# A PSUM bank moves from attention scores to the products beside them

## The chip, the cores and the metric

The kernel runs on all 8 cores of one Trainium2 chip. Each core has five engines with queues of their own: TensorE (PE, matmuls, with its weight loads as PEld), VectorE (DVE), ScalarE (ACT), GpSimd (POOL) and SyncE (SP). They meet through semaphores alone. TensorE writes only to PSUM, which has eight banks; a bank takes one product of 128 x 512 fp32 values. The metric is the device time in microseconds of the slowest core.

## What is computed

One step of a two-layer encoder on prompt frames and a few new sample frames. Layer 0 mixes tokens by windowed attention, layer 1 by a gated MLP; both have a squared-ReLU feed-forward part and a gated embedding. Cut to what matters:

```python
n = rms_norm(h, g_mix[i])
if i % N_MIXERS == 0:
    qkv = n @ w_qkv                       # 16 query heads, 4 key/value heads of 64
    q, k = rms_norm(q, q_g), rms_norm(k, k_g)
    s = einsum(q, k) * HEAD_DIM ** -0.5 - alibi_slopes * dist
    e = jnp.exp(s - m)
    probs = e / (jnp.sum(e) + jnp.exp(sink - m))
    y = (probs @ v) @ w_o
else:
    y, vr = gmlp_mixer(...)               # gelu, norm of v, 8 spatial groups, w_out
h = h + y
n = rms_norm(h, g_ffn[i])
h = h + jnp.square(jax.nn.relu(n @ ffn_w1[i])) @ ffn_w2[i]
gate = jax.nn.sigmoid(rms_norm(h, g_ple[i]) @ ple_w_gate[i])
h = h + gate * (p[i] @ ple_w_proj[i])
```

## The kernel before

Each core has half of one prompt (2048 frames) and 128 sample frames. The features lie on the partitions, the tokens on the columns. The work is done in two passes: pass 0 takes 1024 prompt frames in two groups of 512 columns (groups 0 and 1), pass 1 the other 1024 and the 128 sample frames (group 2). A tile is 128 tokens.

**The order.** A Python list, ORDER, names every step of both passes. Each engine's program walks through the same list and issues what falls to it, so every engine's queue has the same order of steps. `stage_order` makes the list. Where attention runs beside other work it merges two lists by their costs in columns: the projections of the attended tokens of group 0 (`wo`, L1153), then the first half of the feed-forward part for group 0 (`w1`, L1163), beside the attention of the later tiles.

**The steps that the change touches**, with their lines: a score step `sc` is a matmul that brings the bias (L1075) and four that add keys times queries (L1083), for two heads; `ss` is the same for the sample frames (L1106, with L1110 or L1115). ACT takes their exponentials (L1386) and so empties the bank. `pv` (L1097) and `spv` (L1128) multiply by the values, DVE divides by the sums (L1503, L1505, L1507). `tr` (L1139) transposes a tile, DVE copies it (L1513). `wo` is added to h by DVE (L1530); ACT then makes a scaled copy of h (step `cp`, L1327) and its square (step `sq`, L1259). `w1` goes through ReLU on ACT (L1393) and is squared by DVE (L1546). The q and k projections (`qp`, `kp`, L1048) are squared by ACT, summed over a head by PE (L1055) and scaled by DVE, which empties their bank (L1483; L1487 and L1492 for k); the v projections (`vp`, L1063) are copied by ACT (L1367). DVE makes the normed input of all these (L1462).

**The banks.** `tabulate` walks through ORDER once and gives every step that needs a bank the next one of a list. The helper `take` keeps a counter for each list, and the list itself is its name:

```python
    def take(key, banks, name=None):
        name = name or tuple(banks)
        i = ring.get(name, 0)
        ring[name] = i + 1
        b = banks[i % len(banks)]
```

Bank 3 has the small sums, 6 and 7 have `pv`, `spv`, `tr` and the projections `wo` of groups 1 and 2. In the q, k, v stretch, group 0 goes round banks 0, 1, 2, 6, 7, groups 1 (and in pass 0 the halo) round 0, 1, 2 (`pool`), and group 2 round 0, 1. Scores of tiles 0 to 3 go round 4 and 5, those of tiles 4 to 7 and of the sample frames round 4, 5 and 2, and `wo` and `w1` of group 0 in layer 0 round 0 and 1. Before PE writes to a bank, it waits until the last user of that bank has been emptied (semaphores `evicted0` to `evicted7`). PE, like every engine, stands still at such a wait with all that is queued behind.

Of the kernel before, what the change touches and what calls it, by code (L numbers as in the profile page):

```python
# [520 lines left out]
def tabulate():  # L521
# [15 lines left out]
    pool = None  # L537
# [4 lines left out]
    for s in ORDER:  # L542
# [45 lines left out]
        elif k == "ap":  # L588
            AP.mark(s)
            user[2 if s[3] == "h" else s[3], False] = s  # L590
        elif k in ("kp", "qp"):
            if s[4] == 0:
                take(s[:4], [0, 1, 2, 6, 7] if s[2] == 0 else [0, 1] if s[2] == 2 else pool)
            else:
                hb = ("hb",) + s[:4]
                SQ.mark(hb)
                nring += 1
                RING[hb] = nring
                RINGREL[nring] = hb
        elif k == "hb":  # L600
            take(s, [3])
            STAT.mark(s)
            RH.mark(s)
            AD.mark(s)
            ADREL[AD.n] = ("job", s[1:])
        elif k == "vp":
            take(s, [0, 1, 2, 6, 7] if s[2] == 0 else [0, 1] if s[2] == 2 else pool)
            if st == NST - 1 and s[2] != "h" and s[3] >= TPS - 1:
                NV.mark(s)
        elif k == "sc":  # L610
            take(s, [4, 5] if s[2] < 4 else [4, 5, 2])
            PU[s] = (pu // 2 % 4, pu % 2)
            PUREL[s] = holder.get(PU[s])
            holder[PU[s]] = ("pv",) + s[1:4]
            pu += 1
        elif k in ("pv", "spv"):
            take(s, [6, 7])
        elif k == "tr":
            take(s, [6, 7])
        elif k == "ss":  # L620
            take(s, [4, 5, 2])
            if s[3]:
                PU[s] = (pu // 2 % 4, pu % 2)
                PUREL[s] = holder.get(PU[s])
                holder[PU[s]] = ("spv", st, s[2])
                pu += 1
            else:
                PUREL[s] = ("spv", st, s[2] - 2) if s[2] >= 2 else None
        elif k == "wo":
            if s[4] == 0:  # L630
                take(s[:4], [6, 7] if s[2] else [0, 1])
        elif k == "w1":
            if s[2]:
                pool = [0, 1, 2, 6, 7] + [5]
            take(s, pool if s[2] or s[4] else [0, 1])
            AD.mark(s)
            HID.mark(s)
            ADREL[AD.n] = ("hid", s)
        elif k == "w2":
            take(s, pool)  # L640
            H.mark(s)
            user[s[4], False] = s
        elif k == "pg":
            take(s, pool)
            AD.mark(s)
            ADREL[AD.n] = ("h", ("pa",) + s[1:])
        elif k == "sg":
            if s[3]:
                SG.mark(s)
        elif k == "pp":  # L650
            take(s, pool)
        elif k == "pa":
            H.mark(s)
        elif k == "vv":
            take(s, pool)
            SSQ.mark(s)
        elif k == "rv":
            for t in rv_tiles(s):
                RVD.mark((st, t))
                if t == TPS:  # L660
                    for j in range(8):
                        VG.mark(j)
                GN.mark((st, t))
            RVA.mark(s + ("ln",))
            RVA.mark(s + ("exp",))
        elif k == "uu":
            take(s, pool)
            US.mark(s)
        elif k == "sp":
            take(s, pool)  # L670
            PR.mark(s)
        elif k == "wx":
            take(s, pool)
# [1258 lines left out]
```

## Time and profile before

| what | value |
|---|---|
| median of 3 runs | 2015.65 us (2014.02 to 2016.72) |
| the profiled execution | 2014.72 us, span of its slowest core 2013.1 us |
| spans of the eight cores | 2008.5 to 2013.1 us |
| PE busy | 1934.8 us, 96% of the span |
| DVE, ACT, POOL busy | 43%, 38%, 15% |
| attention beside projections and products | 116.3 to 170 us and 1057 to 1170 us |
| q, k and v projections of pass 1 | to about 1050 us |

The profile is that of core 1 unless a row names another. A timeline row has the start in us, the duration in us, the engine, the line of the kernel, the operation and its shapes, and in brackets the idle time before it with what ended that. "x4" merges four instructions that follow each other; a row of a timeline can be cut to the part of such a series that falls into the window asked for.

### The profile page before, as it was taken

To read this page: it belongs to the slowest core of one execution; us is meant where nothing else is said; L and a number is where in the kernel's file an instruction comes from. 1 tells how busy PE (TensorE), PEld (TensorE's weight loads), DVE (VectorE), ACT (ScalarE), POOL (GpSimd) and SP (SyncE) were. 2 spreads that over 40 slices of the span, in tenths; PEclk is the share of its full clock that TensorE was granted. 3 is DMA by queue.
4 is the path that set the end of the run, shared out by engine and by line. 5 is a ranking of instruction groups with operands and counts; after the bars stand their busy time and mean duration, and the time that the engine had idled before them with its cause. 6 is when DMAs were issued, how large, how long until landed. Compare 5 with 4: busy or idle time off the path is not lost.

```text
span 2013.0 us, 34892 instructions; the slowest of 8 cores (2008.5 to 2013.1 us)
## 1 busy us (share of the span) xinstructions
PE 1934.8 (96%) x11764; PEld 997.0 (50%) x11764; DVE 869.8 (43%) x1732; ACT 758.3 (38%) x1541; POOL 299.7 (15%) x353
## 2 busy tenths in 40 slices
PE   6899999999999999998889999999999999999998
PEld 2554444446554444443455455545555545555544
DVE  2554421385562233117454443127756621343226
ACT  4774421263332333114676442115543322332113
POOL 2111102230001200113302110113100012000110
PEclk9899999999999999999999999999999999999999
DMA  8715573344434543428732455321653324434312
GB/s 190 131 28 100 99 126 65 57 74 79 79 65 74 100 79 69 84 53 219 122 59 39 80 99 106 63 48 34 121 111 64 64 53 79 84 63 72 66 22 95
DMA packets 40435, 166.78 MB, mean 83 GB/s; under 512 B 6328, under 2 KB 10936, under 8 KB 28728
## 3 DMA queue, kind: packets, MB, share of 16 engines
q0 software_dynamic: 23936, 137.44, 39.6%
q1 hardware_dynamic: 16328, 27.12, 4.4%
q8 instruction: 100, 1.64, 0.3%
q14 instruction: 71, 0.58, 0.1%
HBM read 290.96 MB, written 11.80 MB: 150 GB/s over the span
## 4 chain that ended last, share of the span: by engine, by line
PE 87%; DVE 5%; issue 3%; ACT 3%; DMA 1%; POOL 0%; DVEq 0%; SPq 0%; ACTq 0%; POOLq 0%
PE pb L1163 23%; PE pb L1174 23%; PE pb L1243 9%; PE pb L1221 8%; PE pb L1213 8%; PE pb L1199 4%; PE pb L1048 3%; PE pb L1153 3%; DVE nT L1462 1%; PE pb L1083 1%; PE pb L1075 1%; PE pb L1232 1%; DVE ad L1584 1%; PE pb L1185 1%; PE pb L1097 1%
## 5 line engine op out<-in xcount | busy, mean ns | idle before, releaser
L1163 PE MATMUL pb<-nT,wr 128*128 128x512 bf16 (+1 forms) x2560 | 480.5, 347 | 2.5 <-ACT rstd L1334 1.8
L1174 PE MATMUL pb<-arena,wr 128*128 128x512 bf16 (+1 forms) x2560 | 471.9, 347 | 0.0
L1174 PEld LDWEIGHTS pb<-arena,wr 128*128 128x128 bf16 x2560 | 229.1, 98 | 241.6
L1163 PEld LDWEIGHTS pb<-nT,wr 128*128 128x128 bf16 x2560 | 227.9, 98 | 238.7 <-issue 3.2
L1546 DVE TENSOR_TENSOR arena<-ad 128x512 bf16<-128x512 f32 x320 | 198.8, 639 | 302.8 <-ACT ad L1393 302.8
L1393 ACT ACTIVATE ad<-pb 128x512 f32<-128x512 f32 x320 | 163.5, 531 | 280.7 <-PE pb L1163 279.3
L1327 ACT ACTIVATE nT<-hT,cn_t 128x512 bf16<-128x512 f32 (+1 forms) x144 | 92.3, 647 | 351.6 <-DVE hT L1557 176.0
L1555 DVE TENSOR_TENSOR tp<-pb,rstd 128x512 f32<-128x512 f32 (+1 forms) x80 | 48.9, 611 | 340.8 <-PE pb L1174 340.6
L1221 PE MATMUL pb<-nT,wr 128*128 128x512 bf16 (+1 forms) x960 | 191.9, 347 | 0.0
L1213 PE MATMUL pb<-wr,nT 128*128 128x384 bf16 x1088 | 181.8, 330 | 3.0 <-ACT arena L1414 2.5
L1243 PE MATMUL pb<-arena,wr 128*128 128x512 bf16 (+1 forms) x960 | 178.8, 349 | 2.5 <-DVE tp L1632 2.1
L1259 ACT ACTIVATE sq<-hT 128x512 bf16<-128x512 f32 (+1 forms) x178 | 100.5, 567 | 190.7 <-DVE hT L1557 178.3
L1213 PEld LDWEIGHTS pb<-wr,nT 128*128 128x128 bf16 x1088 | 107.3, 99 | 76.7 <-issue 8.5
L1243 PEld LDWEIGHTS pb<-arena,wr 128*128 128x128 bf16 x960 | 86.1, 98 | 94.6 <-issue 5.2
L1199 PE MATMUL pb<-nT,wr 128*128 128x512 bf16 (+1 forms) x640 | 128.1, 347 | 0.0
L1674 POOL DMA_DIRECT2D wr<-w x72 | 39.4, 547 | 587.9 <-PE pb L1163 398.7
L1530 DVE TENSOR_TENSOR hT<-pb,hT 128x512 f32<-128x512 f32 (+1 forms) x80 | 48.6, 608 | 166.9 <-PE pb L1243 145.2
L1221 PEld LDWEIGHTS pb<-nT,wr 128*128 128x128 bf16 x960 | 83.2, 98 | 70.7
L1431 ACT ACTIVATE arena<-pb 128x512 bf16<-128x512 f32 (+1 forms) x120 | 63.5, 533 | 129.0 <-PE pb L1221 125.2
L1048 PE MATMUL pb<-nT,wr 128*128 128x512 bf16 (+1 forms) x400 | 91.8, 361 | 13.7 <-DVE nT L1462 5.4
L1604 DVE SCALAR_TENSOR_TENSOR tp<-arena 128x384 bf16<-128x384 bf16 x136 | 74.4, 563 | 68.8 <-ACT arena L1416 54.6
L1734 POOL TENSOR_TENSOR rstd<-rstd,sq 128x512 f32<-128x512 f32 (+1 forms) x66 | 67.8, 1027 | 236.4 <-ACT sq L1259 236.1
(162 smaller groups left out, 1757.0 us busy)
## 6 DMA issues: line engine op xcount, KB each, us to landing
wr<-w POOLq DMA_DIRECT2D x72, 1024.0 KB, 10.1
wr<-w_v POOLq DMA_DIRECT2D x16, 768.0 KB, 8.4
wr<-w_u POOLq DMA_DIRECT2D x16, 768.0 KB, 8.0
wr<-w_x POOLq DMA_DIRECT2D x16, 768.0 KB, 7.7
yT<-hT SPq DMA_DIRECT2D x34, 256.0 KB, 2.2
hT<-xT SPq DMA_DIRECT2D x32, 256.0 KB, 4.9
wr<-w_g POOLq DMA_DIRECT2D x8, 1024.0 KB, 10.1
wr<-w_q POOLq DMA_DIRECT2D x4, 1024.0 KB, 14.3
```

The lines of the kernel that those rows point to most:

```text
L1048: ins = pe.matmul(out[:, i * n:(i + 1) * n], w[:, kc, f:f + 128], x, start=(kc == 0), stop=(kc == 7))
L1163: ins = pe.matmul(out[:, 0:n], w[:, kc, f % 4 * 128:(f % 4 + 1) * 128], nT[:, kc, t0:t0 + n], start=(kc == 0), stop=(kc == 7))
L1174: ins = pe.matmul(out[:, 0:n], w[:, f, :], hidg[gi][:, f, :], start=(i == 0), stop=(i == 31))
L1199: ins = pe.matmul(out[:, i * n:(i + 1) * n], wg[:, kc, f:f + 128], nT[:, kc, t0:t0 + n], start=(kc == 0), stop=(kc == 7))
L1213: ins = pe.matmul(out[:, 0:384], nT[:, kc, t * 128:(t + 1) * 128], w[:, kc, :], start=(kc == 0), stop=(kc == 7))
L1221: ins = pe.matmul(out[:, 0:n], w[:, kc, j * 128:(j + 1) * 128], nT[:, kc, t0:t0 + n], start=(kc == 0), stop=(kc == 7))
L1243: ins = pe.matmul(out[:, 0:n], w[:, f, :], prd[f // 3][:, f % 3, t0:t0 + n], start=(f == 0), stop=(f == 23))
L1259: act.activation(sqr[(i - 1) % 3][:, 0:n], src, AF.Square).then_inc(sqs, 1)
L1327: act.activation(nT[:, c, t0:t0 + n], hT[:, c, t0:t0 + n], AF.Copy, scale=cnt[:, g:g + 1]).then_inc(nas, 1)
L1393: act.activation(r[:, 0:n], pb[b][:, 0:n], AF.Relu).then_inc(ev[b], 1)
L1546: dve.tensor_tensor(hidg[gi][:, f, :], r[:, 0:n], r[:, 0:n], ALU.mult).then_inc(hids, 1)
L1604: dve.scalar_tensor_tensor(tph[SSQ[s] % 2][:, 0:384], x, 1.0, x, ALU.mult, ALU.mult, accum_out=ssq_t[:, t * 8 + j:t * 8 + j + 1]).then_inc ...
```

## The change

Five lists of banks in `tabulate` change. Scores of tiles 4 to 7 and of the sample frames go round banks 4 and 5, no longer 2. The projections `wo` of group 0 and the first feed-forward products `w1` of group 0 in layer 0 go round banks 0, 1 and 2.

```diff
         elif k == "sc":
-            take(s, [4, 5] if s[2] < 4 else [4, 5, 2])
+            take(s, [4, 5])
...
         elif k == "ss":
-            take(s, [4, 5, 2])
+            take(s, [4, 5])
...
             if s[4] == 0:
-                take(s[:4], [6, 7] if s[2] else [0, 1])
+                take(s[:4], [6, 7] if s[2] else [0, 1, 2])
         elif k == "w1":
             if s[2]:
                 pool = [0, 1, 2, 6, 7] + [5]
-            take(s, pool if s[2] or s[4] else [0, 1])
+            take(s, pool if s[2] or s[4] else [0, 1, 2])
```

No instruction is added, removed or moved on any engine; what changes is the bank that an instruction writes or reads and so what it waits for. In the rows below pb0 to pb7 are the banks, nT is the normed input, wr0 to wr5 are slots of weights, arena holds queries, keys, values and exponentials, khal the keys of the tile ahead of the pass, and sq0 to sq2 squares. In pass 0, near the end of the projections, PE has the second half of the last projection (L1153), scores of tile 6, a `pv` of tile 5, two more scores of tile 6, and the first product `w1`. Before:

```order
L1153 MATMUL pb1<-arena,wr4 128x512 x4
L1075 MATMUL pb2<-bias4,identb 128x512 [waits evicted2]
L1083 MATMUL pb2<-arena 128x128 x4
L1097 MATMUL pb7<-arena 128x65 [waits evicted7,evicted4]
L1097 MATMUL pb7<-arena 128x65 x3
L1097 MATMUL pb7<-arena 128x65 [waits evicted5]
L1097 MATMUL pb7<-arena 128x65 x3
L1075 MATMUL pb4<-bias4,identb 128x512 [waits evicted4]
L1083 MATMUL pb4<-arena 128x128 x4
L1075 MATMUL pb5<-bias4,identb 128x512 [waits evicted5]
L1083 MATMUL pb5<-arena 128x128 x4
L1163 MATMUL pb0<-nT,wr5 128x512 [waits w_loaded5,evicted0,h_copied]
```

and now:

```order
L1153 MATMUL pb2<-arena,wr4 128x512 x4
L1075 MATMUL pb5<-bias4,identb 128x512 [waits evicted5]
L1083 MATMUL pb5<-arena 128x128 x4
L1097 MATMUL pb7<-arena 128x65 [waits evicted7,evicted4]
L1097 MATMUL pb7<-arena 128x65 x3
L1097 MATMUL pb7<-arena 128x65 [waits evicted5]
L1097 MATMUL pb7<-arena 128x65 x3
L1075 MATMUL pb4<-bias4,identb 128x512 [waits evicted4]
L1083 MATMUL pb4<-arena 128x128 x4
L1075 MATMUL pb5<-bias4,identb 128x512 [waits evicted5]
L1083 MATMUL pb5<-arena 128x128 x4
L1163 MATMUL pb0<-nT,wr5 128x512 [waits w_loaded5,evicted0,h_copied]
```

The four scores of this piece had banks 2, 4, 5 behind one in bank 5, and now have 5, 4, 5 behind one in bank 4: the last of them has the bank of the second one back.

In pass 1, where group 0's last q projections (L1048) end and the first score and the first v projection of group 1 (L1063) follow, PE had before:

```order
L1048 MATMUL pb2<-nT,wr3 128x512 [waits evicted2]
L1048 MATMUL pb2<-nT,wr3 128x512 x3
L1055 MATMUL pb3<-sq2,blk1 128x512 [waits evicted3,square]
L1048 MATMUL pb2<-nT,wr3 128x512 x4
L1055 MATMUL pb3<-sq0,blk1 128x512 [waits evicted3,square]
L1055 MATMUL pb3<-sq1,blk1 128x512 [waits evicted3,square]
L1075 MATMUL pb4<-bias4,identb 128x512 [waits kv_cleared,halo_kept,evicted4]
L1083 MATMUL pb4<-arena,khal 128x128 [waits evicted0]
L1083 MATMUL pb4<-arena 128x128 [waits evicted7]
L1083 MATMUL pb4<-arena,khal 128x128 [waits evicted1]
L1083 MATMUL pb4<-arena 128x128
L1063 MATMUL pb1<-wr0,nT 128x256 [waits evicted1,norm_applied]
```

and now:

```order
L1048 MATMUL pb2<-nT,wr3 128x512 [waits evicted2]
L1048 MATMUL pb2<-nT,wr3 128x512 x3
L1055 MATMUL pb3<-sq2,blk1 128x512 [waits evicted3,square]
L1048 MATMUL pb2<-nT,wr3 128x512 x4
L1055 MATMUL pb3<-sq0,blk1 128x512 [waits evicted3,square]
L1055 MATMUL pb3<-sq1,blk1 128x512 [waits evicted3,square]
L1075 MATMUL pb4<-bias4,identb 128x512 [waits kv_cleared,halo_kept,evicted4]
L1083 MATMUL pb4<-arena,khal 128x128 [waits evicted0]
L1083 MATMUL pb4<-arena 128x128 [waits evicted7]
L1083 MATMUL pb4<-arena,khal 128x128 [waits evicted1]
L1083 MATMUL pb4<-arena 128x128
L1063 MATMUL pb2<-wr0,nT 128x256 [waits evicted2,norm_applied]
```

The v projection in the last row had the bank of the last q projection but one, and now has that of the last one.

In the same pass, where group 1's last q projection ends and the k projection of group 2 begins, before:

```order
L1048 MATMUL pb2<-nT,wr3 128x512 x4
L1097 MATMUL pb7<-arena 128x65 [waits evicted7,evicted4]
L1097 MATMUL pb7<-arena 128x65 x3
L1097 MATMUL pb7<-arena 128x65 [waits evicted5]
L1097 MATMUL pb7<-arena 128x65 x3
L1075 MATMUL pb4<-bias4,identb 128x512 [waits evicted4]
L1083 MATMUL pb4<-arena 128x128 x4
L1055 MATMUL pb3<-sq2,blk1 128x512 [waits evicted3,square]
L1075 MATMUL pb5<-bias4,identb 128x512 [waits evicted5]
L1083 MATMUL pb5<-arena 128x128 x4
L1048 MATMUL pb0<-nT,wr0 128x128 [waits evicted0,norm_applied]
```

and now:

```order
L1048 MATMUL pb0<-nT,wr3 128x512 x4
L1097 MATMUL pb7<-arena 128x65 [waits evicted7,evicted4]
L1097 MATMUL pb7<-arena 128x65 x3
L1097 MATMUL pb7<-arena 128x65 [waits evicted5]
L1097 MATMUL pb7<-arena 128x65 x3
L1075 MATMUL pb4<-bias4,identb 128x512 [waits evicted4]
L1083 MATMUL pb4<-arena 128x128 x4
L1055 MATMUL pb3<-sq2,blk1 128x512 [waits evicted3,square]
L1075 MATMUL pb5<-bias4,identb 128x512 [waits evicted5]
L1083 MATMUL pb5<-arena 128x128 x4
L1048 MATMUL pb0<-nT,wr0 128x128 [waits evicted0,norm_applied]
```

The last row reads alike in both, but the q projection in the first row, which had bank 2, now has bank 0, and so is what the k projection waits for.

## Rows read from the trace of the kernel before

**Rows 1.** The page, busy time of the engines.
```profile
PE 1934.8 (96%) x11764; PEld 997.0 (50%) x11764; DVE 869.8 (43%) x1732; ACT 758.3 (38%) x1541; POOL 299.7 (15%) x353
```

**Rows 2.** What PE waits for, whole span: us in total, times, longest.
```profile
PE pb L1075 <- ACT arena L1386: 2.9, 6, 1.1
...
PE pb L1153 <- DVE arena L1513: 2.4, 2, 1.4
...
PE pb L1163 <- ACT rstd L1334: 1.8, 1, 1.8
...
PE pb L1153 <- DVE hT L1530: 1.6, 1, 1.6
```

**Rows 3.** Busy time in stretches; columns as in rows 10, which name them.
```profile
116.30:170.00 53.70, 53.27 (x438) 29.99 (x439) 25.12 (x67) 32.37 (x81) 9.19 (x9) 0.97 0.22 41
...
1057.00:1170.00 113.00, 109.22 (x843) 59.58 (x844) 52.17 (x116) 62.82 (x165) 21.31 (x26) 1.00 0.33 57
```

**Rows 4.** Timeline of ACT and of PE, feed-forward products of pass 0.
```profile
172.30 0.60 ACT L1393 ACTIVATE ad<-pb 128x512 f32<-128x512 f32 x1 [1.57 <-PE pb L1163]
...
173.77 3.62 PE L1163 MATMUL pb<-nT,wr 128*128 128x512 bf16 x16
```

**Rows 5.** Timeline of PE and ACT, scores of tile 6, pass 0.
```profile
139.43 0.38 PE L1075 MATMUL pb<-bias,identb 128*128 128x512 bf16 x1
...
140.51 0.64 ACT L1386 ACTIVATE arena<-pb 128x256 bf16<-128x256 f32 x2
```

**Rows 6.** Timeline of PE and DVE, first v projection, pass 1.
```profile
989.65 0.37 PE L1063 MATMUL pb<-wr,nT 128*128 128x256 bf16 x1 [2.82 <-DVE arena L1483]
...
988.66 0.74 DVE L1483 SCALAR_TENSOR_TENSOR arena<-pb,gq,ad 128x512 bf16<-128x512 f32 x1
...
990.64 0.74 DVE L1483 SCALAR_TENSOR_TENSOR arena<-pb,gq,ad 128x512 bf16<-128x512 f32 x1
```

**Rows 7.** Timeline of PE and DVE, sample k and q projections.
```profile
1032.18 0.44 PE L1048 MATMUL pb<-nT,wr 128*128 128x128 bf16 x5
...
1039.53 0.37 PE L1048 MATMUL pb<-nT,wr 128*128 128x128 bf16 x2 [3.48 <-DVE arena L1492]
...
1033.52 0.75 DVE L1483 SCALAR_TENSOR_TENSOR arena<-pb,gq,ad 128x512 bf16<-128x512 f32 x1 [0.89 <-ACT ad L1359]
...
1037.43 0.35 DVE L1487 SCALAR_TENSOR_TENSOR arena<-pb,cn_t,ad 128x128 f32<-128x128 f32 x1 [2.28 <-ACT ad L1359]
...
1038.68 0.70 DVE L1492 SCALAR_TENSOR_TENSOR arena<-pb,cn_t,ad 64x128 bf16<-64x128 f32 x2
```

**Rows 8.** Timeline of PE and ACT, sample and tile 5 scores, pass 1.
```profile
1064.18 0.38 PE L1106 MATMUL pb<-bias,identb 128*128 128x512 bf16 x1
...
1064.66 0.76 ACT L1386 ACTIVATE arena<-pb 128x128 bf16<-128x128 f32 x4
...
1070.32 0.38 PE L1075 MATMUL pb<-bias,identb 128*128 128x512 bf16 x1
...
1070.80 0.64 ACT L1386 ACTIVATE arena<-pb 128x256 bf16<-128x256 f32 x2
```

**Rows 9.** Timeline of PE, attention alone in pass 1.
```profile
1053.16 0.32 PE L1097 MATMUL pb<-arena 128*128 128x65 bf16 x5 [1.11 <-DVE bbc L1507]
```

**Rows 10.** Busy time, granted clock and DMA from 1034 to 1049, core 1, then core 7.
```profile
core 1: us, PE busy (x) PEld busy (x) DVE busy (x) ACT busy (x) POOL busy (x), PEclk, DMA share, GB/s
...
1034.00:1049.00 15.00, 11.50 (x138) 9.99 (x136) 5.50 (x21) 7.51 (x20) 1.68 (x3) 0.77 0.67 121
...
1034.00:1049.00 15.00, 11.10 (x159) 9.35 (x160) 6.98 (x24) 9.74 (x26) 1.68 (x3) 1.00 0.47 80
```

**Rows 11.** Span and mean granted clock of a core.
```profile
core 7: 2013.0 us, clock 0.989
```

**Rows 12.** Timeline of PE, attention beside products in pass 1.
```profile
1109.18 0.22 PE L1153 MATMUL pb<-arena,wr 128*128 128x128 bf16 x1 [1.65 <-DVE hT L1530]
...
1127.29 0.28 PE L1097 MATMUL pb<-arena 128*128 128x65 bf16 x4 [2.13 <-DVE bbc L1507]
```

## The prediction, made before the change was run

> **What bounds the kernel now.** The page was read first: PE is busy 96% of the span [rows 1], and its own matmuls make up most of the chain that ended last. PE works without a pause through most of the program, so any pause that is added to it is added to the time, and a bank that is handed to a job can save at most a pause that PE now makes. The next view, the list of what PE waits for over the whole span, shows how little there is to save: 1.8 us and 1.6 us of waits ahead of the feed-forward products and the projections, both for another engine's arithmetic, and 2.4 us for the copy of a transpose [rows 2]. The stretches that the change is about are the two in which attention runs beside projections and feed-forward products: PE is busy 53.27 of 53.70 us in pass 0 and 109.22 of 113.00 us in pass 1 [rows 3]. Then the timelines of PE, ACT and DVE around single score products were read against the order of the program. A score product may start when the exponentials (ACT, L1386) of the product that had its bank before have ended; a projection may start when DVE or ACT has emptied its bank. So the question for each job is: which job had this bank before it, and when was that emptied, against the start of the job in this trace.
>
> **Part 1, a third bank for the group 0 projections and products (wo, w1): worth nothing.** There are 80 such jobs. The one with the least room starts at 173.77; the product two before it, which had its bank, was emptied by the ReLU that ends at 172.30 + 0.60 = 172.90 [rows 4]. That leaves 0.87 us to spare, and all others have more. None waits for its bank, so a bank more saves 0. Bounds from both sides: not below 0, since the queue order is the same; at most the 1.8 + 1.6 + 2.4 us of [rows 2] if those waits were bank waits, which their releasers deny (the 1.6 us is a wait in a group 2 projection, whose banks 6 and 7 are left as they are).
>
> **Part 2, one bank less for the scores.** In a ring of three a score product needs the exponentials of the third one back; in a ring of two, those of the second one back. ACT does its work in program order, and ahead of these exponentials stand, from each projection, the copy and the square of the new h (L1327, L1259), which wait for DVE's addition, which waits for PE. So there are places where the second one back is not done. I compared all 72 score products of this kind with it: 13 start before their new predecessor's exponentials end. From the end of a releaser to PE's start goes 0.15 us: L1492 ends at 1038.68 + 0.70 = 1039.38 and PE starts at 1039.53 [rows 7].
> - Pass 0, tile 6: the product at 139.43 now needs the exponentials at 140.51 + 0.64 = 141.15, which stand behind a copy and a square of the last projection [rows 5]. PE would start at 141.30: +1.87 us. The next score product, at 141.84, has then room.
> - Pass 1, sample scores: the product at 1064.18 needs exponentials that end at 1064.66 + 0.76 = 1065.42: start at 1065.57, +1.39 us. The two small stalls just ahead of it (0.36 us together) are inside this one, since its releaser does not move with them.
> - Pass 1, tile 5: the product at 1070.32 needs 1070.80 + 0.64 = 1071.44: start at 1071.59, +1.27 us [rows 8]. Here the chain (PE projection, DVE addition, ACT copy, square, exponentials) begins at PE itself, behind the first stall, so it moves with it and the second stall is full.
> - The other shortages are in the two stretches with attention alone (near 112 and 1051). There PE waits for DVE anyway, in pass 1 for 1.11 us before 1053.16 [rows 9], and so in pass 0. The score products would start up to 1.2 us late there, and are still done before DVE lets PE go on: taken as 0, at most 1.2 us in each pass.
> Sum of part 2: 1.87 + 1.39 + 1.27 = 4.53 us.
>
> **Part 3, what the diff does not say: the ring of banks 0, 1, 2 is shared.** The helper keeps one counter for each list of banks. The list 0, 1, 2 is also that of pass 1's second-group q, k and v projections. The 40 jobs of pass 0 (8 projections and 32 products) that used to count on the list 0, 1 now count on this one, and 40 is not a multiple of 3: in pass 1 every job of that ring gets the bank next to its old one. Inside the ring that changes nothing, but at both of its ends the neighbours use fixed lists, and there two jobs get a bank that was used last.
> - The first v projection, at 989.65, waits today for the q job emptied at 988.66 + 0.74 = 989.40, with 0.25 us to its start. It would wait for the next q job, emptied at 990.64 + 0.74 = 991.38 [rows 6]: start at 991.63, +1.98 us. DVE is working without a pause on these steps, so that end does not move.
> - The sample k projection, at 1032.18, would take the bank of the last q job, emptied at 1033.52 + 0.75 = 1034.27: start at 1034.42, +2.24 us. The long wait before 1039.53 does not swallow it: it ends a chain (ACT, then L1487 and L1492 on DVE) that begins with this very k projection, and DVE itself stands idle for 2.28 us in it, waiting for ACT [rows 7].
> Sum of part 3: 4.22 us.
>
> **Clock.** PE's clock is at 1.2 in place of 2.4 GHz in a few stretches, after PE has been idle. Where the k projection and the wait of 3.48 us stand, core 1 shows a mean of 0.77 over 15 us, core 7 shows 1.00 [rows 10]. Core 7, at 2013.0 us [rows 11], is as long as core 1 without it, so the slowest of eight could get longer by it. The price is at most 15 x (1 - 0.77) = 3.4 us; the other bound is -1 us, if PE is idle where it now works at the low clock (at 989.65 it starts slow, and starts 1.98 us later). I take +1.0, nearer to zero, since core 1 already pays it and a maximum over eight cores moves by a part of the price.
>
> **Sum.** 0 + 4.53 + 4.22 + 1.0 = 9.75 us on the profiled span: 2013.1 to about 2022.8 us. That execution took 2014.72 us, 1.6 around its span, and lies 0.9 under the median, so the median should go from 2015.65 to **2025.4 us**, 0.48% slower. About 0.2% (4.0 us) is what a measurement of this kernel can tell from no change.
>
> The rule that would speak for more product banks: a group of matmuls should rotate through banks, so that emptying one overlaps the next group. The Trainium skill says so in "Perfetto Trace Analysis", Optimizing Tensor Performance, Matmuls. By that rule the third product bank is the gain and the row with 0.87 us to spare in [rows 4] says that two already rotate far enough; for the scores the same rule says what part 2 works out. By the rule alone, taken for the products only, the sum would be a gain of at most the 5.8 us of [rows 2].
>
> **Rivals.**
> - *Later waits swallow the stalls.* PE waits today 1.65 us before 1109.18 and 2.13 us before 1127.29 [rows 12]. If the engines behind these waits had backlogs of their own, a late PE would find them done: 8.75 - 3.78 = 5.0 us stay, 2020.6 us. For it: both are waits for DVE. Against: DVE reaches both behind a ReLU or addition that PE's own products feed, so it is late with PE.
> - *The clock falls in more places.* New pauses of 1.3 to 2.2 us in stretches that are dense today; two more low stretches at 3.4 us each: 2015.65 + 8.75 + 6.8 = 2031.2 us. Against: PE waits 2.13 us before 1127.29, and the page shows the full clock there.
> - *Faster: the products did wait for their banks.* If the waits of 1.8, 1.6 and 2.4 us in [rows 2] went with the third bank and parts 2 and 3 were free, 2015.65 - 5.8 = 2009.9 us. It decides from the point where the room of a product's bank is under 0.15 us; the least is 0.87.
> - *Within 0.2%.* A part of the rings does not meet as I read it (the shared counter), and the first rival holds as well: 4.53 - 3.78 = 0.8 us, 2016.4 us.
>
> **Chances.** Forecast 0.72, swallowed stalls 0.12, more clock falls 0.08, no change 0.05, faster 0.03. The forecast's own range is 2022 to 2029 (clock from -1 to +3.4, the runs' spread of 1.3 us either way). With the first rival taken in, less 0.4 us, and a little over the top: 2020.2 to 2029.5. Faster 0.03, within 0.2% 0.06 (a little of the first rival), slower 0.91.
>
> **What would show it.** In the profile after: a wait of PE for ACT's exponentials of about 1.9 us near 139 to 141; the wait before the first v projection of pass 1 4.8 instead of 2.82 us; a new wait of about 2.2 us before the sample k projection; two waits of about 1.4 and 1.3 us in the sample and tile 5 scores (L1106 and L1075); waits of PE for ACT's L1386 in all about 4.5 us longer than the 2.9 us of [rows 2]; no change in the waits of L1163. It is wrong if the two waits in the q, k, v stretch are as before (part 3 falls), or if all are there and the span grew by much less (the first rival), or if the clock is low in stretches where it is full today.

## The result and the profile after

The changed kernel takes 2030.14 us (median of 4, 2029.09 to 2030.56). The kernel before, run beside it, takes 2015.65 us. The ratio is 1.0073, 95% interval 1.0061 to 1.0086: slower, by 14.5 us where 9.75 were forecast, and 0.6 us above the top of the range. (Some executions of every version fell into a slower state, in which one or both halves of the chip, four cores each and called dies in the views, have a lower clock; all medians and ratios here are of the others.)

The slowest core after is core 6 (span 2029.3 us), but 192 of its matmul records are missing, so what follows is read on core 1, which has all of them and is also the core of [rows 1] to [rows 9]. The page of core 1 after, busy time of the engines, which answers to [rows 1]:

```profile
PE 1942.2 (96%) x11764; PEld 1002.6 (49%) x11764; DVE 869.8 (43%) x1732; ACT 761.4 (38%) x1541; POOL 299.2 (15%) x353
```

This row already splits the loss. The same 11764 matmuls keep PE busy for 1942.2 us where it was 1934.8, so 7.4 us longer, and of the span PE is idle for 86.1 us where it was 78.3, so 7.8 us longer. Waits alone would lengthen only the second. The view of spans by core comes next:

```profile
core 1: 2028.3 us, clock 0.985
...
core 5: 2021.5 us, clock 0.988
...
core 6: 2029.3 us, clock 0.985
...
core 7: 2027.1 us, clock 0.985
```

Core 1 has grown from 2013.1 to 2028.3 us, that is 15.2, and core 7 from the 2013.0 of [rows 11] to 2027.1. Core 5 is the odd one at 2021.5 with a clock of 0.988. Now what PE waits for on core 1 (us in total, times, longest):

```profile
PE pb L1075 <- ACT arena L1386: 6.1, 8, 1.7
...
PE pb L1063 <- DVE arena L1483: 4.8, 1, 4.8
...
PE pb L1097 <- DVE bbc L1507: 3.1, 3, 2.1
...
PE pb L1048 <- DVE arena L1483: 2.3, 1, 2.3
...
PE pb L1153 <- DVE arena L1513: 2.4, 2, 1.4
...
PE pb L1163 <- ACT rstd L1334: 1.8, 1, 1.8
...
PE pb L1153 <- DVE hT L1530: 1.6, 1, 1.6
...
PE pb L1106 <- ACT arena L1386: 0.8, 1, 0.8
```

Beside [rows 2] three things have changed and three have not. Waits of scores for exponentials (L1386) went from 2.9 to 6.1 + 0.8 = 6.9 us, by 4.0. The v projection's wait went from 2.8 to 4.8 us, and a wait of 2.3 us of a k projection for L1483 is new: together 4.3. The waits of products and projections for the norm, for the addition and for the transposed copy are 1.8, 1.6 and 2.4 us, as they were. The third product bank took none of them away.

The single places, from PE's timeline on core 1 (start, length, and in brackets the wait and its releaser):

```profile
142.04 0.38 PE L1075 MATMUL pb<-bias,identb 128*128 128x512 bf16 x1 [1.71 <-ACT arena L1386]
...
995.65 1.86 PE L1063 MATMUL pb<-wr,nT 128*128 128x256 bf16 x8 [4.77 <-DVE arena L1483]
...
1041.40 1.15 PE L1048 MATMUL pb<-nT,wr 128*128 128x128 bf16 x8 [2.26 <-DVE arena L1483]
...
1050.47 1.76 PE L1048 MATMUL pb<-nT,wr 128*128 128x128 bf16 x15 [3.48 <-DVE arena L1492]
...
1076.56 0.38 PE L1106 MATMUL pb<-bias,identb 128*128 128x512 bf16 x1 [0.85 <-ACT arena L1386]
...
1083.87 0.38 PE L1075 MATMUL pb<-bias,identb 128*128 128x512 bf16 x1 [1.10 <-ACT arena L1386]
...
1122.72 0.61 PE L1153 MATMUL pb<-arena,wr 128*128 128x128 bf16 x8 [1.64 <-DVE hT L1530]
...
1140.83 0.41 PE L1097 MATMUL pb<-arena 128*128 128x65 bf16 x8 [2.13 <-DVE bbc L1507]
```

Each forecast stall is here. Of the score product of tile 6 PE waits 1.71 us [rows 5]. The v projection waits 4.77 where it waited 2.82 [rows 6], so 1.95 more (forecast 1.98). The sample k projection waits 2.26 (forecast 2.24), and the 3.48 us wait behind it is as long as before [rows 7]. The sample scores wait 0.85 at this product beside the two small stalls, and tile 5 waits 1.10 [rows 8]. The waits of 1.64 and 2.13 us that the first rival counted on are as long as in [rows 12] to 0.01 us: they swallowed nothing.

So 8.3 us are waits of the forecast kinds (4.0 + 4.3). PE's waits for L1507, in the stretches with attention alone and further on, are 3.1 us where the same list of before has 4.6, so 1.5 of the 8.3 are swallowed there, as was forecast for those stretches; 6.8 are left of the 15.2, and 0.7 us is at the start of the program, ahead of everything that the change touches, where the first projection starts at 20.85 and not at 20.17. The rest is in the column for the granted clock. Busy time in stretches of core 1 before, then of core 1 after (us, then PE, PEld, DVE, ACT, POOL busy, granted clock, DMA share, GB/s):

```profile
425.00:445.00 20.00, 17.02 (x112) 10.16 (x110) 15.16 (x37) 16.31 (x29) 4.53 (x5) 1.00 0.69 124
...
985.00:1005.00 20.00, 15.75 (x124) 10.56 (x125) 10.02 (x24) 12.26 (x34) 0.00 (x0) 0.83 0.94 129
...
1120.00:1140.00 20.00, 17.86 (x123) 9.24 (x121) 9.38 (x22) 6.89 (x16) 0.53 (x1) 1.00 0.70 124
```

```profile
118.00:172.00 54.00, 51.88 (x432) 29.25 (x431) 24.83 (x67) 32.78 (x81) 9.18 (x9) 0.98 0.22 41
...
425.00:445.00 20.00, 17.01 (x101) 9.71 (x100) 13.76 (x32) 16.94 (x29) 5.97 (x8) 0.91 0.62 105
...
985.00:1005.00 20.00, 12.93 (x77) 7.80 (x75) 10.32 (x13) 11.29 (x26) 3.24 (x3) 0.74 1.03 161
...
1040.00:1060.00 20.00, 15.10 (x161) 12.68 (x161) 6.10 (x21) 8.39 (x23) 1.68 (x3) 0.74 0.53 93
...
1068.00:1185.00 117.00, 111.20 (x842) 59.95 (x843) 52.15 (x116) 62.93 (x165) 21.31 (x26) 0.99 0.29 55
...
1138.00:1150.00 12.00, 9.87 (x65) 4.81 (x64) 5.34 (x14) 2.39 (x4) 0.53 (x1) 0.86 0.36 63
```

In the stretches of [rows 3], PE is now idle 2.1 of 54 us in pass 0, where it was idle 0.4, and 5.8 of 117 in pass 1, where it was 3.8. And the clock has changed in four places. Near 430 us it went from 1.00 to 0.91 on this core (20 x 0.09 = 1.8 us), near 990 from 0.83 to 0.74 (1.8 us), around the sample projections from the 0.77 over 15 us of [rows 10] to 0.74 over 20 us (3.4 to 5.2, 1.8 us more), and after the 2.13 us wait from 1.00 to 0.86 (12 x 0.14 = 1.7 us). That makes 7.1 us at the most, since a low clock costs nothing where PE waits, beside 15.2 - 6.8 - 0.7 = 7.7 that are to be explained. The starts of the same PE jobs in both traces say what each place cost core 1: about 0.9 us near 433, 0.7 behind the v projection, 1.7 behind the sample k projection and 1.7 behind the 2.13 us wait, 5.0 in all. The fall near 430 us lies behind no new pause: PE waits 3.0 us there for POOL before and after, and five of the eight cores show 0.83 there before the change, all eight 0.91 after it. The last fall is the telling one: the wait ahead of it is the same row as in [rows 12], 2.13 us, and before the change none of the eight cores shows a clock under 1.00 from 1120 to 1140. After it seven do. PE's timeline on core 1, the 16 matmuls behind the wait before, then the same 16 after:

```profile
1127.54 3.61 PE L1163 MATMUL pb<-nT,wr 128*128 128x512 bf16 x16
...
1141.08 5.30 PE L1163 MATMUL pb<-nT,wr 128*128 128x512 bf16 x16
```

They take 1.7 us more with nothing in between that they wait for. The eighth core is core 5:

```profile
1040.00:1060.00 20.00, 15.04 (x199) 12.26 (x198) 8.55 (x32) 11.43 (x31) 1.68 (x3) 0.92 0.71 130
...
1135.00:1150.00 15.00, 14.23 (x79) 6.86 (x80) 7.12 (x15) 3.58 (x6) 0.53 (x1) 1.00 0.48 106
```

It has all the waits of core 1 (that of the v projection is 0.5 us shorter), 0.92 over 1040 to 1060 where they show 0.74 or 0.75, and 1.00 after the 2.13 us wait. It ends 4 to 8 us before them.

### The profile page after: what moved, and what is told of

It is laid out like the page before. It is cut to its first block, busy times and chain, and to the rows that moved or that the text cites. A ratio compares the mean times of both kernels' runs of the same rounds, so it can differ in the third digit from the quotient of the medians.

```text
span 2029.3 us, 34700 instructions; the slowest of 8 cores (2021.5 to 2029.3 us)
## 1 busy us (share of the span) xinstructions
PE 1931.8 (95%) x11572; PEld 1002.4 (49%) x11764; DVE 868.7 (43%) x1732; ACT 759.7 (37%) x1541; POOL 299.4 (15%) x353
## 3 DMA queue, kind: packets, MB, share of 16 engines
q8 instruction: 100, 1.64, 0.3%
## 4 chain that ended last, share of the span: by engine, by line
PE 86%; DVE 5%; issue 4%; ACT 3%; DMA 1%; DVEq 0%; POOL 0%; SPq 0%; ACTq 0%; POOLq 0%
PE pb L1163 23%; PE pb L1174 22%; PE pb L1243 9%; PE pb L1221 8%; PE pb L1213 7%; PE pb L1199 4%; PE pb L1048 3%; PE pb L1153 3%; DVE nT L1462 1%; PE pb L1083 1%; PE pb L1075 1%; PE pb L1232 1%; PE pb L1185 1%; DVE ad L1584 1%; PE pb L1063 1%
## 5 line engine op out<-in xcount | busy, mean ns | idle before, releaser
L1163 PE MATMUL pb<-nT,wr 128*128 128x512 bf16 (+1 forms) x2501 | 476.5, 347 | 5.8 <-ACT rstd L1334 1.8
L1163 PEld LDWEIGHTS pb<-nT,wr 128*128 128x128 bf16 x2560 | 228.4, 98 | 239.8 <-issue 5.3
L1243 PEld LDWEIGHTS pb<-arena,wr 128*128 128x128 bf16 x960 | 86.1, 98 | 94.7 <-issue 5.6
L1048 PE MATMUL pb<-nT,wr 128*128 128x512 bf16 (+1 forms) x387 | 91.9, 369 | 16.7 <-DVE nT L1462 5.1
```

The lines of the kernel that those rows point to most:

```text
L1048: ins = pe.matmul(out[:, i * n:(i + 1) * n], w[:, kc, f:f + 128], x, start=(kc == 0), stop=(kc == 7))
L1163: ins = pe.matmul(out[:, 0:n], w[:, kc, f % 4 * 128:(f % 4 + 1) * 128], nT[:, kc, t0:t0 + n], start=(kc == 0), stop=(kc == 7))
L1243: ins = pe.matmul(out[:, 0:n], w[:, f, :], prd[f // 3][:, f % 3, t0:t0 + n], start=(f == 0), stop=(f == 23))
```

## Experiments

Two theories were set against each other. **Clock theory:** the waits cost what was forecast, about 8.7 us, and the other 5 or 6 us are TensorE running at 1.2 in place of 2.4 GHz after pauses. **Rival:** the waits cost more than their rows say, because each also delays work on other engines that PE waits for later. Ratios are to the kernel before in the same set of runs, with the 95% interval.

**One part at a time: the scores alone.**

```diff
 elif k == "sc":
-    take(s, [4, 5] if s[2] < 4 else [4, 5, 2])
+    take(s, [4, 5])
...
 elif k == "ss":
-    take(s, [4, 5, 2])
+    take(s, [4, 5])
```

> Only the scores go to banks 4 and 5; the projections and products keep banks 0 and 1, and the ring of banks 0, 1, 2 keeps its old positions. My theory: the three stalls of the scores cost 1.87 + 1.39 + 1.27 = 4.5 us, and the two in pass 1 shift the wait of 2.13 us (before 1127) so that the clock falls there as it does after the change: about 1.5 us more, 2022 us in all; the first v projection (near 990) and the sample k projection (near 1032) show the waits of before. Rival, that the clock falls only where the pauses of the q, k, v stretch are longer: 4.5 us alone, 2020.7 us. Rival, that the scores alone cause the whole loss: 2030 us.

1.0032 (1.0019 to 1.0046), 2023.67 us. That is 6.5 us by the ratio, where part 2 of the forecast says 4.5. The longer spans of this run go with the lower clocks. The stretch near 1040 on core 0, then on core 6:

```profile
core 0: 2017.7 us, clock 0.989
...
core 6: 2021.0 us, clock 0.987
...
1036.00:1051.00 15.00, 11.24 (x163) 9.49 (x164) 6.97 (x24) 9.74 (x27) 1.69 (x3) 1.00 0.50 84
...
1036.00:1051.00 15.00, 11.47 (x140) 10.11 (x138) 5.10 (x17) 7.27 (x20) 1.15 (x2) 0.77 0.55 95
```

Cores 2, 4, 6 and 7, the ones with low stretches near 1041 and 1133, span 2019.7 to 2021.5 us; cores 0, 1, 3 and 5, without them, 2014.8 to 2017.7. The metric is that of the slowest core, so it pays for the clock.

**The ring, without the scores and without a third bank.**

```diff
 if k == "begin":
     pool = [0, 1, 2]
+    if st:
+        ring[0, 1, 2] += 1
```

> The kernel before with one thing changed: the counter of the ring 0, 1, 2 is moved on by one at the start of pass 1, as the change does by accident. My theory: the first v projection waits 1.98 us longer and the sample k projection 2.24 us, 4.2 us together, and with them the clock stays low longer after the first and falls earlier around the second, 2.4 us more: 2022.8 us. Rival, that the clock has nothing to do with these pauses: 2020.4 us. Rival, that the later waits for DVE swallow the stalls: under 2018 us.

1.0034 (1.0021 to 1.0046), 2023.51 us, 6.9 us by the ratio where part 3 says 4.2. PE's timeline on core 1:

```profile
991.46 1.93 PE L1065 MATMUL pb<-wr,nT 128*128 128x256 bf16 x8 [4.65 <-DVE arena L1485]
...
1036.85 1.22 PE L1050 MATMUL pb<-nT,wr 128*128 128x128 bf16 x8 [2.13 <-DVE arena L1485]
```

The two waits, 4.65 and 2.13 us, are those of the changed kernel, though no job of this one has another list of banks. A single step of a counter makes them. So part 3 of the forecast is shown. Its surplus goes with the clock: from 1036 to 1051 us four cores (0, 1, 4 and 6) show 0.89 and the other four 0.66 to 0.70, where the kernel before has 1.00 on six cores and 0.77 on two from 1034 to 1049, and cores 0 and 1 have another fall behind it (0.86 over 1043 to 1067).

**The whole change, but the moved bank counted apart**, so that the ring of pass 1 is as before.

```diff
-    take(s[:4], [6, 7] if s[2] else [0, 1, 2])
+    take(s[:4], [6, 7] if s[2] else [0, 1, 2], None if s[2] else "own")
...
-    take(s, pool if s[2] or s[4] else [0, 1, 2])
+    take(s, pool if s[2] or s[4] else [0, 1, 2], None if s[2] or s[4] else "own")
```

> The whole change, but the group 0 projections and products count on a ring of their own, so that the q, k and v projections of pass 1 keep their banks. My theory: the third product bank is worth nothing and the shared counter is the second cause, so this is as long as the run with only the scores changed, within 0.5 us (about 2022 us), with the waits of before at the v and k projections. Rival, that the third product bank gains or costs: it differs from that run by more than 1 us. Rival, that the shared counter doesn't matter: 2030 us, as after the change.

1.0027 (1.0014 to 1.0040), 2022.27 us. This is the scores alone (1.0032) plus a third product bank, and it is the same within the intervals: the bank is worth nothing that can be measured. (The ratios are 1 us apart, twice the 0.5 expected, with some 2.7 us either way on each.)

**The changed kernel with its pauses filled.** Constant matmuls go into three of PE's pauses, each into a free bank that its next job overwrites: 9 before the sample k projection, 13 before the sample q projection, 8 before the value product with the 2.13 us wait. Everything else is computed as before.

```diff
+            if s in FILL:
+                of, many = FILL[s]
+                fb, fn = BANK[of]
+                if fn > 1:
+                    pe.wait_ge(ev[fb], fn - 1)
+                for _ in range(many):
+                    pe.matmul(pb[fb][:], identb[:], bias4[:, 0:4, :].rearrange("p a b -> p (a b)"), start=True, stop=True)
```

> The changed kernel with work put into three of PE's pauses of pass 1: 9 matmuls of 128x512 ahead of the sample k projection, 13 ahead of the sample q projection and 8 ahead of the pv that waits 2.13 us, all of constants and into a bank that the next job overwrites; they fill 1.9, 2.8 and 1.7 us of the pauses and no more. My theory, that the clock falls are the rest of the loss: the falls near 1042, 1049 and 1141 are gone, 3 to 5.5 us less than after the change, 2024.6 to 2027 us. Rival, that the clock column only goes along with the waits and costs nothing: 2030 us or a little more.

1.0034 (1.0019 to 1.0048), 2023.71 us: 6.4 us less than the changed kernel by the medians, 7.9 by the ratios, and more than the 3 to 5.5 expected. Core 1 in the two stretches that showed 0.74 and 0.86:

```profile
1040.00:1060.00 20.00, 17.74 (x216) 12.97 (x215) 8.76 (x33) 11.35 (x31) 1.68 (x3) 1.00 0.68 119
...
1138.00:1150.00 12.00, 12.00 (x63) 5.74 (x62) 5.14 (x8) 3.58 (x6) 0.53 (x1) 1.00 0.68 131
```

The clock is 1.00 in both. The fillers add 30 matmuls, some 6.5 us of PE work, and the kernel is faster by about as much. Not all of that comes from the three places: from 1425 to 1440 core 1 shows 0.89 in the changed kernel and 1.00 in the same stretch here (1418 to 1433), though no filler stands there. That fall is gone on seven of the eight cores.

**Only the first two pauses filled**, the fall after the 2.13 us wait left in place.

```diff
 FILL = {
     ('kp', 1, 2, 0, 0): (('vp', 1, 2, 8), 9),
     ('qp', 1, 2, 0, 0): (('sc', 1, 3, 2, 0), 13),
-    ('pv', 1, 7, 3): (('w1', 1, 0, 15, 0), 8),
 }
```

> The changed kernel with constant matmuls in two pauses only: 9 before the sample's k projection and 13 before its first q projection. The third place, 8 before the last value product with the wait of 2.13 us, is left as in the changed kernel. Filling all three gave 6.2 us back. Clock theory: the stretches near 1042 and 1049 go, that near 1141 stays or moves with the shift, and 4 to 5 us of the 6.2 come back (2025 to 2026 beside 2030). Rival (nearly all of the gain lay at one place): either about 6 us back with the fall near 1141 gone too, which would mean that it follows from the earlier ones, or under 2 us.

1.0052 (1.0035 to 1.0069), 2025.50 us: 4.6 us under the changed kernel by the medians, 4.2 by the ratios, as the 4 to 5 expected. All eight cores keep the fall after the 2.13 us wait (it starts between 1132.7 and 1138.3), so it doesn't follow from the earlier falls. The intervals of this run and of the one before it overlap, so how the gain divides among the places is only roughly known.

**Is a shift enough?** The kernel before, with 12 constant matmuls back to back ahead of a product, which make no pause.

```diff
+FILL = {('w1', 1, 0, 10, 0): (('w1', 1, 0, 10, 0), 12)}
```

> The kernel before with 12 constant matmuls of 128x512 put ahead of the first-layer product 10 of pass 1, into that product's own bank, which it overwrites. They are issued back to back, so they make no pause; they only move everything behind them by 12 x 0.216 = 2.6 us. Clock theory: whether the pause of 2.13 us ahead of the last value product takes the clock down depends on where it comes in time, not on its length, so a pure shift can be enough for the fall that the changed kernel shows there: then the time is before plus 2.6 plus about 1.5 us (about 4.1 more) on the cores where it falls, and the low stretch begins near 1130. Rival (the fall needs a longer or another pause): no low stretch near 1130 on any core, and before plus 2.6 us.

1.0015 (1.0003 to 1.0027), 2018.47 us: 3.0 us by the ratio, with 0.6 to 5.4 as its interval, so the time alone can't tell 4.1 us from 2.6. The trace does. In the profiled execution cores 1, 3, 4 and 5 show a fall after the 2.13 us wait, and cores 0, 2, 6 and 7 show none. The wait and the ten microseconds behind it on core 1, then on core 7:

```profile
1129.06 0.41 PE L1109 MATMUL pb<-arena 128*128 128x65 bf16 x8 [2.13 <-DVE bbc L1519]
...
1130.00:1140.00 10.00, 10.00 (x47) 4.44 (x46) 3.83 (x7) 2.39 (x4) 0.53 (x1) 0.85 0.43 70
...
1128.17 0.41 PE L1109 MATMUL pb<-arena 128*128 128x65 bf16 x8 [2.13 <-DVE bbc L1519]
...
1130.00:1140.00 10.00, 10.00 (x54) 4.79 (x53) 4.06 (x6) 2.99 (x5) 0.53 (x1) 1.00 0.65 120
```

The wait is 2.13 us on both and comes within 1 us of the same moment. One pays 10 x 0.15 = 1.5 us, the other nothing. With work shifted by 2.6 us four cores have the fall, where before none had it, so the rival's forecast, no fall at all, is refuted. But a shift does not bring it by itself. In the kernel with the counter moved by one, the same wait of 2.13 us comes 6 to 12 us later than before and no core falls. Counted over the profiled executions, the cores whose clock falls at this wait are 0 of 8 before, 0 with the counter moved by one, 2 with it moved by two, 2 in the whole change with its own ring, 4 with the scores alone, 4 with the shift, 7 after the change and 8 with two pauses filled. Each count is from one execution, so how much they vary between executions of one kernel isn't known, and a rule that tells from the wait alone which core falls can't be had from these rows.

**The counter moved on by two**, which spares the v projection its wait.

```diff
     pool = [0, 1, 2]
+    if st:
+        ring[0, 1, 2] += 2
```

> The kernel before with the counter of the ring 0, 1, 2 moved on by two places at the start of pass 1 (the change moves it by one there). Nothing else differs. Ring theory: it is the place in the ring, not the third bank, that decides which emptied bank the v projection and the sample's k projection get. Moved by two, the v projection that waits 2.82 us before gets a bank emptied some 0.5 to 0.9 us earlier and the sample's k projection does not wait, so the time is that of before or up to 1 us less (2015 to 2019 beside about 2016), unless the clock falls elsewhere. Rival (any move of the counter costs, because the order was fitted to the old places): 4 us or more above before, as with the move by one.

1.0017 (1.0006 to 1.0029), 2018.72 us: slower, where equal or up to 1 us faster was expected. The view of PE on core 1 shows why nothing was gained:

```profile
991.39 1.59 PE L1065 MATMUL pb<-wr,nT 128*128 128x256 bf16 x6 [0.46 <-DVE arena L1485]
...
993.93 0.37 PE L1065 MATMUL pb<-wr,nT 128*128 128x256 bf16 x1 [0.95 <-DVE nT L1464]
...
997.32 0.63 PE L1077 MATMUL pb<-bias,identb 128*128 128x512 bf16 x1
...
985.00:1005.00 20.00, 15.89 (x100) 9.54 (x98) 11.12 (x17) 12.33 (x31) 2.94 (x3) 0.74 1.03 161
```

The wait is 0.46 us and not 2.82. But PE now comes too early for its input: within this one projection it waits 0.95 and then 0.29 us for DVE's normed tokens, where before it had no such wait here. So 1.2 of the 2.4 us come back at another engine. And the clock over these 20 us is 0.74 and not 0.83; the score product at 997.32 takes 0.63 us where one at full clock takes 0.38 [rows 5]. Together they take the whole gain. The 3.4 us of loss go with falls elsewhere: the two slowest cores, 2 and 5 (2019.2 and 2018.8 us), have low stretches that the kernel before lacks, near 1057 (on core 2 a clock of 0.80 over 1040 to 1065) and behind the 2.13 us wait (0.83 over 1130 to 1140). The ring's rival (every move costs 4 us or more) isn't excluded by the time, whose interval is 1.2 to 5.8 us. Against it speaks the trace: neither of the two waits that the move by one makes is there.

**The kernel before with seven pauses filled.** The fillers are as above; the sizes are in the text on record.

```diff
+FILL = {
+    ('nc', 0, 1): (('rs', 0, 'gn', 1), 11),
+    ('hb', 'qp', 1, 0, 7): (('vp', 1, 1, 6), 5),
+    ('vp', 1, 1, 4): (('vp', 1, 1, 6), 11),
+    ('qp', 1, 2, 0, 0): (('sc', 1, 4, 0, 0), 14),
+    ('pv', 1, 7, 3): (('rs', 1, 'pn0', 1), 8),
+    ('vv', 1, 0, 1, 1): (('rs', 1, 'gn', 2), 9),
+    ('wx', 1, 0, 0): (('rs', 1, 'fn1', 2), 4),
+}
```

> The kernel before with constant matmuls of 128x512 (some 0.216 us each) in seven pauses of TensorE, each into a free bank that its next user overwrites: 11 before the norm's product at 431.6, 5 and 11 before the products at 985.84 and 989.65, 14 at 1039.53, 8 at 1127.29, 9 at 1416.07, 4 at 1617.58. The order and all waits are as before. Clock theory: the low stretches near 987 (6.8 us), 1038 (6.8), 1417 (3.4) and 1618 (3.4), and that near 433 on the cores that have it, go; each gives back up to half its length, 3 to 10 us in all, so 2006 to 2013 beside about 2016. Rival (TensorE's low clock lies beside other engines' work that ends later anyway, or the fillers run past their pauses): before within 2 us, or some us above it.

0.9981 (0.9970 to 0.9992), 2011.89 us, 3.8 us by the ratio: at the low end of what was expected. The falls near 433, 1038, 1417 and 1618 are gone on all cores; that near 987 stayed, 3.4 to 6.8 us long.

**More pauses filled**, in three kernels: the kernel before, the same with the counter moved by two, and the changed kernel. To the places above come those near 114, 116, 949 and 963 us.

```diff
+    ('pv', 0, 4, 0): (('wo', 0, 0, 0), 3),
+    ('wo', 0, 0, 0, 0): (('wo', 0, 0, 0), 5),
+    ('kp', 1, 0, 0, 0): (('sc', 1, 0, 0, 1), 11),
+    ('hb', 'kp', 1, 0, 1): (('sc', 1, 0, 0, 1), 6),
...
+    ('vp', 1, 1, 4): (('sc', 1, 0, 0, 1), 12),
```

The last line is 21 in the changed kernel, and isn't there with the counter moved by two.

> The kernel before with the same fillers and 12 more before the v projection's product at 989.65. Against the seven places filled first (3.4 us below before), those near 114, 116, 949 and 963 are new, and the low stretches near 117 (3.4 us) and 949 (10.2) are the ones left to win. Clock theory: both go or shrink and 2 to 6 us more come back, so 2007 to 2011 where before is 2016. Rival (at the start of pass 1 TensorE waits for the norm's chain on other engines, which doesn't end sooner for a fuller TensorE): 2011 to 2014.

0.9964 (0.9951 to 0.9977), 2007.72 us: 7 us faster than the kernel before by the ratio, and the fastest version of this study. It computes the same and changes no bank.

> The changed kernel with fillers at the same places (21 before the v projection's product, where the wait is longer; 9, 13 and 8 at the three places of the earlier run of the changed kernel). Its distance to the kernel before with the same fillers is the price of the change without the clock. By the forecast's own terms that is the scores' stalls 4.5 us and the q, k, v banks' 4.2 us: 8.7 us, to which the clock had added about 5. If so the distance is 7 to 10 us. Rival (the 14 us are waits, and the fillers only gave back what any kernel gets from them): the distance stays near 14 us.

1.0009 (0.9999 to 1.0019), 2017.01 us. The two kernels differ by the change and by the sizes of the fillers, which follow the pauses of each, and both have nearly the full clock. The view of spans by core, first without the change, then with it:

```profile
core 3: 2004.7 us, clock 0.996
...
die 0 (median of its cores): 2004.3 us, clock 0.996
...
die 1 (median of its cores): 2003.4 us, clock 0.996
```

```profile
core 3: 2015.3 us, clock 0.996
...
die 0 (median of its cores): 2014.0 us, clock 0.996
...
die 1 (median of its cores): 2012.2 us, clock 0.996
```

The medians are 2017.01 - 2007.72 = 9.3 us apart and the ratios 0.45%, 9.1 us. Forecast for the stalls alone: 8.75. The rival, 14 us, is refuted. Core 3 with the change, over the v projection:

```profile
989.48 4.69 PE L995 MATMUL pb<-bias,identb 128*128 128x512 bf16 x21
...
994.39 1.22 PE L1086 MATMUL pb<-wr,nT 128*128 128x256 bf16 x8 [0.21 <-DVE arena L1506]
```

The 21 fillers stand in the place of the 4.77 us wait, and the projection still waits 0.21 us for its bank, so they don't hold it up.

> The kernel before with the counter of the ring moved on by two at pass 1 (so that the v projection doesn't wait there) and with constant matmuls of 128x512 in TensorE's pauses, each in a free bank: 3 and 5 near 114 and 116 us, 11 before 431.6, 11, 6 and 6 before 949.3, 963.1 and 985.8, 14 before 1039.5, 8 before 1127.3, 9 before 1416.1, 4 before 1617.6. The move by two alone took the wait of 2.82 us away and gave no time, since the low stretch near 988 grew to 10.2 us. Clock theory: with the pauses filled that low stretch doesn't grow and the wait's 1 to 3 us are won as well, so 1 to 3 us below the same fillers without the move. Rival (the wait that goes is found again further on, at another engine): the same time as the same fillers without the move, within 1 us.

0.9976 (0.9966 to 0.9986), 2010.98 us: 2.4 us slower than with the old counter by the ratio, where 1 to 3 us faster was expected. Its granted clock is low near 990 on all eight cores and the other's on none. It had no filler before the v projection, whose wait has shrunk to 0.9 us, and behind it PE waits for DVE's normed tokens three times, 1.7 us in all on core 1, the longest here:

```profile
987.34 0.37 PE L1086 MATMUL pb<-wr,nT 128*128 128x256 bf16 x1 [1.05 <-DVE nT L1485]
```

The kernel with the old counter has none of these waits. So the rival, that the wait is found again at another engine, is in part what happened. With the low clock on top, this doesn't tell what the ring's place is worth once the clock is full; that stays open.

## Why the prediction was right and where it was wrong

**Part 1, the third product bank, 0.** Right. The waits of L1163 and L1153 are the same to 0.1 us, and the change with its own counter is no faster than the scores alone.

**Part 2, scores on two banks, 4.53 us.** Right. PE's waits for L1386 grew by 4.0 us on core 1. Where PE's jobs start in the two filled kernels on core 3, the distance between the same jobs grows by 2.07, 1.34 and 1.17 us at the three places (forecast 1.87, 1.39, 1.27). In the stretch with attention alone it grows by 1.25 us and shrinks again by 1.02, nearly the 0 that was taken.

**Part 3, the shared counter, 4.22 us.** Right, and the part that the diff doesn't show. The waits grew by 1.95 and 2.26 us (forecast 1.98 and 2.24), the distance of the two filled kernels grows by 1.95 us at each, and a kernel with nothing changed but the counter has both.

**The rival that later waits swallow the stalls.** It did not happen: 1.64 and 2.13 us as before. The reason given, that DVE reaches them behind PE's own products, fits.

**Clock, +1.0 us with -1 to +3.4 as bounds.** This is the step that failed; the mechanism was named and its size was wrong. It measured 5.2 to 5.6 us: the changed kernel is 14.5 us slower by the medians and 14.7 by the ratio, and between the filled kernels 9.3 and 9.1 us are left. Three judgements in it failed. I looked for a fall at one place, the sample projections. At the v projection I saw only a gain of up to 1 us, and the stretch at low clock grew there and cost core 1 0.7 us; behind the 2.13 us wait I priced nothing, and the fall cost 1.7 us. I took a place that core 1 already paid for as paid, and it cost 1.7 us more. And the slowest of eight is not moved by a part of the price when nearly all get it: before, two cores had the low clock near 1040, after it all eight, seven of them at 0.79 over 1036 to 1060. (Another 0.9 us on core 1, near 433, lies behind a wait that the change leaves as it was.)

The rival with more falls was given 0.08 against "PE waits 2.13 us before 1127.29, and the page shows the full clock there". That row was read as a safe wait. It was a wait that happened to be harmless: the same 2.13 us brought a fall on seven of eight cores after the change and on four of eight after a mere shift. The rival's 2031.2 us was 1 us off, but partly by luck: it counted two more falls at 3.4 us, and the runs show smaller ones, at 0.7 to 1.7 us each, in more places. The likeliest case was wrong, and the range, whose top took the spread and one fall, ended 0.6 us too low.

The Trainium skill says in "TensorE: Matmul & The Clock Gate", section "A second HAM failure mode: psum-queue depth-cycling", that in one kernel frequent short idles of TensorE between groups of matmuls, where banks are cycled, made its clock swing between half and full. The trace agrees, and here single waits were enough: with waits of 0.9 to 4.8 us for banks in a stream of matmuls, core 1 shows 0.74 over 20 us around the sample projections and 0.86 over 12 us behind the wait of 2.13 us.

## What to carry to other kernels

Before a bank is moved, ask of every job which job had its bank before and when that was emptied; and look for counters that are shared between phases, since changing one list's length shifts the others' places and can cost as much as the change itself. Where TensorE is busy 96% of the time, a new pause of 1 to 2 us has two prices, its own length and some 1.7 us more, now and then twice that, for the clock behind it, also on cores and in places that the old trace shows as full: price each as a possible fall, and for the slowest of eight cores take the full price. And a pause that can't be removed can be filled with matmuls that nobody reads, which took 0.36% off the kernel before.

## What the runs showed of the hardware

The same wait of 2.13 us was followed by a full clock on 8 of 8 cores before and with the counter moved by one, on 4 of 8 when the work was shifted by 2.6 us, and on 1 of 8 after the change, so its length alone doesn't decide. Where the clock fell behind it, the next 16 matmuls of 128x512 took 5.30 us and not 3.61. Cutting a wait of 2.82 us to 0.46 where PE works at the low clock gave nothing: 1.2 us came back as waits for DVE, and the mean clock over 20 us went from 0.83 to 0.74. Some 30 matmuls without use, 6.5 us of PE work, made the changed kernel 6.4 us faster. But a higher mean clock is not all gain: the kernel before with all of these pauses filled reached 0.996, where core 1 unfilled shows 0.988 (0.8% of the span, 16 us), and only 7 us came back. One part of the rest is shown: the 11 fillers near 949 us first wait 2.51 us for their bank (DVE, L1606) and then take 3.97 us, so that the first projection of pass 1 starts some 2.7 us later, against the jobs ahead of it, than without them. Whether the remainder is low clock that lay where PE waited anyway isn't shown.
